# Two blocks of a sample's attention scores, moved to other steps of a prompt round

## The chip, the cores and the metric

The kernel runs on one core of a Trainium2 chip. The time is the device time of one execution in microseconds (us). The core has five engines, each with its own queue of instructions that it works off in order: TensorE (PE) multiplies, VectorE (DVE) and ScalarE (ACT) work on what it leaves in its accumulator banks (PSUM), GpSimd (POOL) and SyncE (SP) mostly start transfers (DMA). They wait for each other by counting semaphores.

## The reference, cut to what matters

One step of a two-layer decoder: a pooling layer with a mixture of experts, then an attention layer (shared keys and values, a forget gate) with a mixture of experts. The step serves a prompt of 512 + 16 rows and 8 samples of 4 new rows, each with 2048 cached rows in 16 pages. The change lies in the attention, where a sample's scores run over its cached pages:

```
k_past = cache_k[page_table].reshape(n_s, past_len, N_HEADS, HEAD_DIM)
v_past = cache_v[page_table].reshape(n_s, past_len, N_HEADS, HEAD_DIM)
...
s_past = einsum('nqhd,nkhd->nhqk', q, k_past) * ATTN_SCALE
s_past = s_past + cq - c_past.transpose(0, 2, 1)[:, :, None, :]
...
p = softmax(concatenate([s_past, s_new], axis=-1), axis=-1)
out = einsum('nhqk,nkhd->nqhd', p[..., :past], v_past)
...
hp = hp + op.reshape(hp.shape) @ w_o[j]
```

The prompt's own attention is the usual one, causal, over 16 heads and 528 rows.

## The kernel before, in words

The attention is written as 8 rounds, one for each sample i. A round is a list of numbered steps, and every engine's program walks through the same steps: the tables of step numbers (`QK`, `HI`, `K0`, ...) set where in its queue an engine finds each piece. Beside a sample's attention, rounds 0 to 3 carry the projections of queries, keys and values, and rounds 4 to 7, the **prompt's rounds**, carry the prompt's attention: 32 steps, 8 for each of four heads. Only `PromptTicks`, the table of rounds 4 to 7, is touched.

*A sample's part of a prompt round.* The keys of a sample lie in two units (`KU[0]`, `KU[1]`, 16 pages of half the heads each). VectorE transposes a unit in place, eight pieces of 128 x 1024 (line 2433): unit 0 of the next sample at steps `K0` (15 to 30 of the round before), unit 1 at steps `K1`. The scores (function `qk`, line 1492) come in four parts of 32 products, parts 0 and 1 from unit 0, parts 2 and 3 from unit 1; each product is 32 rows deep and 512 keys wide, and all four parts add up in banks 0 to 3. Parts stand at the four steps of `QK`. Part 0 waits for the eight transposed pieces (`kt_done0`) and for the scores of the new rows (`sn_ready`, line 2473). After part 1, and after part 3, `qk_done` is raised. After that come maximum, exponential, transposes of the probabilities (line 1507) and the values in four chunks of four pages (line 1395): chunk 0 at step 27 of its own round, chunks 1, 2 and 3 at steps 2, 10 and 18 of the next.

*The prompt's part.* A head has three score steps S (steps 0, 3, 5 of its 8; line 1433), after each of which VectorE takes the maximum (line 2483), ScalarE the exponential (line 1902) and VectorE the scaling (line 2499); three transpose steps T (steps 4, 7, 9; lines 1442 and 1444), copied out by ScalarE (lines 1915 to 1919); and two value steps V (steps 6 and 10; line 1456), copied out by ScalarE (lines 1927 to 1932). The last T and V of a head thus stand at steps 1 and 2 of the next head. The first score step of a head uses the bank out of which ScalarE copies the value step 6 of the head before.

*SyncE's queue in a round* (function `attention_loads`, lines 684, 679, 692): wait for `qk_done` of unit 0, then load unit 0 of the next sample (16 loads of 256 KB); wait for value chunk 2 of the sample before, then load chunk 0 (4 of 512 KB); wait for `qk_done` of unit 1, then load unit 1 of the next sample; wait for the scores, then load the next bias rows; wait for chunk 3 of the sample before, then load chunk 1; wait for chunk 0, load chunk 2; wait for chunk 1, load chunk 3. GpSimd stages a head's queries, keys and values in small loads.

At one step the order on TensorE is: a score part, a value chunk, the sample's transposes, then the prompt's own step:

```
                for n in range(T.N):
                    if n in T.QK:
                        qk(T.QK.index(n))
                    if value_chunk(i, n):
                        values(*value_chunk(i, n))
                    ...
                    else:
                        prompt(i, n)
```

Of the kernel before, what the change touches and what calls it, by code (L numbers as in the profile page):

```python
# [73 lines left out]
class ProjectTicks:  # L74
# [6 lines left out]
    N = 39  # L81
    QK = (0, 2, 16, 18)
    HI = (6, 10)
# [11 lines left out]
class FirstTicks(ProjectTicks):  # L95
    N = 45
    QK = (3, 5, 22, 24)
    SCORE = (25, 26)
# [12 lines left out]
class PromptTicks:  # L111
# [2 lines left out]
    S = (0, 3, 5)  # L114
    T = (4, 7, GROUPS + 1)
    V = (6, GROUPS + 2)
    QK = (6, 8, 14, 16)
    MID = 2
    HI = (10, 18)
    OB, OT = 20, 26  # L120
# [13 lines left out]
def value_chunk(i, n):  # L134

    T = ticks(i)
    if i > PHASE and n == T.MID:
        return i - 1, 1
    if i and n in T.HI:
        return i - 1, 2 + T.HI.index(n)  # L140
    if n in T.LO:
        return i, T.LO.index(n)
    return None
# [148 lines left out]
def build(nc, A, O):  # L292

    ctx = ExitStack()
    with ctx:
# [679 lines left out]
        def _(pe):  # L975
# [498 lines left out]
            def attention(i):  # L1474

                def qk(part):

                    h, s2 = part // 2, part % 2
                    if s2 == 0:
                        pe.wait_ge(sem(f"kt_done{h}"), 8 * (i + 1))  # L1480
                        if h == 0:
                            if i:
                                pe.wait_ge(sem("sn_ready"), i + 1)
                            else:
                                pe.wait_ge(sem("qb_ready"), 1)
                            after(pe, sem("ptt_ready"), 5 * i)
                    for e in range(2):
                        for a in range(4):
                            lo = 2 * (4 * s2 + a) + e
                            for x in range(4):  # L1490
                                rows = slice(32 * x, 32 * x + 32)
                                mm = pe.matmul(PS[32 * a:32 * a + 32, x, :], QB32[rows, 16 * h + lo, :], KU[h][rows, :, 32 * lo:32 * lo + 32],  # L1492
                                               start=(part == 0 and e == 0), stop=(part == 3 and e == 1),
                                               tile_position=(32 * x, 32 * a), skip_group_check=True)
                    if s2:
                        mm.then_inc(sem("qk_done"), 1)
# [14 lines left out]
# [4 lines that stand above are left out]
# [1206 lines left out]
```

## Time and profile before

| | |
|---|---|
| three runs | 1407.0, 1410.33, 1413.3 us; median 1410.33 |
| the profiled execution | 1410.16 us, of which 1408.1 us span from the first instruction to the last |
| TensorE busy | 1292.0 us (92%), mean granted clock 0.94 |
| VectorE, ScalarE, GpSimd busy | 513.0, 309.1, 168.8 us |
| DMA | 437.00 MB, mean 310 GB/s |
| the prompt's rounds | from 728.14 to 987.70 us |

TensorE's clock has two levels here, granted clock 1.00 (2.4 GHz) and 0.50 (1.2 GHz); a mean in between tells how long each stood. In the rows below a time in brackets is the idle time of the engine just before the row, with what ended it. `x64` at the scores are two records for each of 32 products.

### The profile page before, as it was taken

To read this page: it belongs to the slowest core of one execution; us is meant where nothing else is said; L and a number is where in the kernel's file an instruction comes from. 1 tells how busy PE (TensorE), PEld (TensorE's weight loads), DVE (VectorE), ACT (ScalarE), POOL (GpSimd) and SP (SyncE) were. 2 spreads that over 40 slices of the span, in tenths; PEclk is the share of its full clock that TensorE was granted. 3 is DMA by queue.
4 is the path that set the end of the run, shared out by engine and by line. 5 is a ranking of instruction groups with operands and counts; after the bars stand their busy time and mean duration, and the time that the engine had idled before them with its cause. 6 is when DMAs were issued, how large, how long until landed. Compare 5 with 4: busy or idle time off the path is not lost.

```text
span 1408.1 us, 36243 instructions
## 1 busy us (share of the span) xinstructions
PE 1292.0 (92%) x15268; PEld 976.8 (69%) x15268; DVE 513.0 (36%) x1323; ACT 309.1 (22%) x767; POOL 168.8 (12%) x202
## 2 busy tenths in 40 slices
PE   6979999999897999999989799979998799999996
PEld 5869999998545767667665455545446799999983
DVE  3740000000275636464655556664026200000005
ACT  2201111111141131414145353535011011111110
POOL 3110000010202111121211111211000100000003
PEclk9969999999988999999999787989998799999999
DMA  8959999998998799899988797976273599999986
GB/s 280 384 179 364 387 389 391 389 391 336 335 361 277 229 319 344 293 345 306 347 275 291 261 314 243 332 235 227 109 283 142 204 375 385 391 390 390 390 320 209
DMA packets 147222, 437.00 MB, mean 310 GB/s; under 512 B 20711, under 2 KB 51304, under 8 KB 138270
## 3 DMA queue, kind: packets, MB, share of 16 engines
q1 hardware_dynamic: 99494, 367.58, 70.6%
q10 hardware_dynamic: 37296, 38.09, 8.3%
q0 software_dynamic: 10320, 29.79, 6.7%
q8 instruction: 76, 1.25, 0.4%
q14 instruction: 36, 0.29, 0.1%
HBM read 406.32 MB, written 29.44 MB: 309 GB/s over the span
## 4 chain that ended last, share of the span: by engine, by line
PE 64%; issue 12%; DMA 7%; DVE 6%; SPq 4%; ACT 4%; ACTq 1%; POOL 1%; DVEq 0%; POOLq 0%
PE PS L1102 12%; PE PS L1106 11%; PE PS L1355 9%; PE PS L1134 6%; PE PS L1139 6%; PE PS L1492 5%; PE PS L1024 3%; DMA W<-in_cache_v 3%; PE PS L1395 3%; SPq L684 2%; PE PS L1433 2%; PE PS L1456 2%; DMA KV<-in_cache_k 1%; PE PS L1117 1%; PE PS L1442 1%
## 5 line engine op out<-in xcount | busy, mean ns | idle before, releaser
L1106 PE MATMUL PS<-W,KV 128*32 128x128 f32 x3072 | 345.5, 275 | 0.0
L1102 PE MATMUL PS<-W,KV 128*32 128x384 f32 x3072 | 342.2, 491 | 3.2 <-DVE KV L2054 3.2
L1106 PEld LDWEIGHTS PS<-W,KV 128*32 128x32 f32 x3072 | 337.7, 111 | 2.2
L2294 DVE TENSOR_TENSOR KV<-KV,PS 128x384 f32<-128x384 f32 x32 | 17.7, 554 | 482.8 <-PE PS L1120 426.7
L1355 PE MATMUL PS<-W 128*128 128x256 f32 x768 | 177.6, 385 | 0.7 <-ACT KV L1764 0.7
L1355 PEld LDWEIGHTS PS<-W 128*128 128x128 f32 x768 | 143.9, 192 | 31.4 <-issue 11.1
L1134 PE MATMUL PS<-W,KV 128*32 128x384 f32 x1440 | 162.2, 488 | 0.0
L1139 PE MATMUL PS<-W,KV 128*32 128x256 f32 x960 | 162.2, 327 | 0.0
L2433 DVE STREAM_TRANSPOSE KV<-KV 128x1024 f32<-128x1024 f32 x128 | 155.5, 1230 | 8.1 <-DMA KV<-in_cache_k 8.0
L1102 PEld LDWEIGHTS PS<-W,KV 128*32 128x32 f32 x3072 | 150.8, 110 | 4.5 <-DVE KV L2054 4.1
L1139 PEld LDWEIGHTS PS<-W,KV 128*32 128x32 f32 x960 | 95.6, 109 | 14.4
L1395 PE MATMUL PS<-W 128*32 128x256 f32 x1024 | 77.0, 443 | 14.5 <-DMA W<-in_cache_v 11.4
L1134 PEld LDWEIGHTS PS<-W,KV 128*32 128x32 f32 x1440 | 67.9, 109 | 22.3 <-issue 19.1
L1492 PE MATMUL PS<-KV,W 32*32 32x512 f32 x2048 | 79.3, 633 | 1.1 <-DVE KV L2433 1.1
L933 POOL TENSOR_TENSOR W<-W,gains 128x2048 f32<-128x2048 f32 x12 | 43.3, 3608 | 260.0 <-DMA W<-in_w_kvf 201.0
L1395 PEld LDWEIGHTS PS<-W 128*32 128x32 f32 x1024 | 37.7, 123 | 42.1 <-issue 27.5
L1675 ACT ACTIVATE KV<-PS 128x768 f32<-128x768 f32 x30 | 24.4, 812 | 186.1 <-PE PS L1139 186.1
L1024 PE MATMUL PS<-C,KV 96*128 96x96 f32 (+1 forms) x288 | 44.0, 301 | 21.9 <-DMA KV<-xs,IDX 11.5
L1433 PE MATMUL PS<-W 65*128 65x144 f32 (+2 forms) x192 | 55.1, 403 | 5.7 <-ACT W L1928 5.7
L1551 PE MATMUL PS<-KV,W 128*128 128x512 f32 x128 | 57.7, 610 | 2.2 <-DVE H L2666 1.8
L1902 ACT ACTIVATE W<-PS,W 128x144 f32<-128x144 f32 (+4 forms) x80 | 38.2, 484 | 88.7 <-DVE W L2483 88.6
L1024 PEld LDWEIGHTS PS<-C,KV 96*128 96x128 f32 (+1 forms) x288 | 37.2, 206 | 25.8 <-DMA KV<-xs,IDX 11.7
(305 smaller groups left out, 1449.8 us busy)
## 6 DMA issues: line engine op xcount, KB each, us to landing
W<-in_w_gate SPq DMA_DIRECT2D x32, 2048.0 KB, 14.5
W<-in_w_up SPq DMA_DIRECT2D x32, 2048.0 KB, 15.7
W<-in_w_down SPq DMA_DIRECT2D x32, 2048.0 KB
KV<-in_cache_k SPq DMA_DIRECT2D x256, 256.0 KB, 5.4
W<-in_cache_v SPq DMA_DIRECT2D x128, 512.0 KB, 8.2
yd<-KV ACTq DMA_DIRECT2D x30, 288.0 KB, 8.0
W<-in_w_kvf SPq DMA_DIRECT2D x4, 2048.0 KB, 18.2
W<-in_w_kvf ACTq DMA_DIRECT2D x8, 1024.0 KB, 7.8
```

Source lines behind the costliest of these rows:

```text
L933: pool.tensor_tensor(WB[j % 2], WB[j % 2], g, ALU.mult).then_inc(sem("wb_ready"), 1)
L1024: mm = pe.transpose(PS[:, bank + k // 4, (k % 4) * P:(k % 4) * P + r], s, ident[0:r, 0:r])
L1102: pe.matmul(PS[32 * q:32 * q + 32, bank, 0:WIDE], x, w[:, k, 0:WIDE], start=(k == 0), stop=(k == KC - 1), tile_position=(0, 32 * q), skip_ ...
L1106: mm = pe.matmul(PS[CAP:P, bank, P * q:P * q + P], x, w[:, k, WIDE:FF], start=(k == 0 and q == 0), stop=(k == KC - 1), tile_position=(0, C ...
L1134: pe.matmul(PS[32 * q:32 * q + 32, 5 + n, 0:WIDE], h, w[:, f, n * WIDE:n * WIDE + WIDE], start=(f == 0), stop=(f == FC - 1), tile_position ...
L1139: mm = pe.matmul(PS[CAP:P, b, at:at + n], h, w[:, f, rest + lo:rest + lo + n], start=(f == 0 and at == 0), stop=(f == FC - 1), tile_positi ...
L1355: mm = pe.matmul(PS[:, b, 0:GW], XTP[:, k, t * P:t * P + P], WB[j % 2][:, k, :], start=(k == 0), stop=(k == KC - 1))
L1395: mm = pe.matmul(PS[32 * a:32 * a + 32, 5, 256:512], PTT[:, CH * ch + g, 32 * a:32 * a + 32], v, start=(g == 0), stop=(g == CH - 1 and not ...
L1433: mm = pe.matmul(PS[0:r, bank, at:at + k1 - k0], q[:, lo:hi], kt[:, k0:k1], start=True, stop=True)
L1492: mm = pe.matmul(PS[32 * a:32 * a + 32, x, :], QB32[rows, 16 * h + lo, :], KU[h][rows, :, 32 * lo:32 * lo + 32], start=(part == 0 and e == ...
L1551: mm = pe.matmul(PS[0:r, 2 * (t % 2) + n, :], OTS[:, k, t * P:t * P + r], w[n][:, k, :], start=(k == 0), stop=(k == HP - 1))
L2433: dve.transpose(pages, pages).then_inc(sem(f"kt_done{h}"), 1)
```

## The change

The scores' parts 0 and 1 (the first key unit) of the prompt's rounds stand at steps 1 and 3, in place of steps 6 and 8. Parts 2 and 3 stay at 14 and 16.

```
@@ -114,7 +114,7 @@
     S = (0, 3, 5)
     T = (4, 7, GROUPS + 1)
     V = (6, GROUPS + 2)
-    QK = (6, 8, 14, 16)
+    QK = (1, 3, 14, 16)
     MID = 2
     HI = (10, 18)
     OB, OT = 20, 26
```

The order of instructions differs on TensorE alone. Its queue at the start of round 4, the first of the prompt's rounds, from the end of the first score step (line 1433, 16x16) on; line 1492 are a sample's scores. Before:

```order
L1433 MATMUL PS<-W 16x16
L1433 MATMUL PS<-W 128x400
L1444 MATMUL PS<-C,W 16x128 x2
L1444 MATMUL PS<-C,W 16x16
L1442 MATMUL PS<-C,W 128x128 x3
L1433 MATMUL PS<-W 128x512
L1433 MATMUL PS<-W 128x16
L1492 MATMUL PS<-KV,W 32x512 x32
L1456 MATMUL PS<-W 64x144
L1456 MATMUL PS<-W 64x128 x4
L1442 MATMUL PS<-C,W 128x128 x4
L1492 MATMUL PS<-KV,W 32x512 x32
```

The same place after the change:

```order
L1433 MATMUL PS<-W 16x16
L1492 MATMUL PS<-KV,W 32x512 x64
L1433 MATMUL PS<-W 128x400
L1444 MATMUL PS<-C,W 16x128 x2
L1444 MATMUL PS<-C,W 16x16
L1442 MATMUL PS<-C,W 128x128 x3
L1433 MATMUL PS<-W 128x512
L1433 MATMUL PS<-W 128x16
L1456 MATMUL PS<-W 64x144
L1456 MATMUL PS<-W 64x128 x4
L1442 MATMUL PS<-C,W 128x128 x4
L1433 MATMUL PS<-W 128x144
```

Both parts now stand between the first score step and the second; the value step (line 1456) follows the third score step directly, and the next head's first score step (128x144) follows the transposes.

TensorE's queue at the start of round 5, and of rounds 6 and 7 in the same way; line 1395 is value chunk 1 of the sample before, the lines 1442, 1444 and 1456 ahead of the second score step (128x400) are the end of the head before. Before:

```order
L1433 MATMUL PS<-W 16x16
L1442 MATMUL PS<-C,W 128x128 x4
L1444 MATMUL PS<-C,W 16x128
L1395 MATMUL PS<-W 32x256 x16
L1456 MATMUL PS<-W 64x128 x9
L1433 MATMUL PS<-W 128x400
```

After:

```order
L1433 MATMUL PS<-W 16x16
L1492 MATMUL PS<-KV,W 32x512 x32
L1442 MATMUL PS<-C,W 128x128 x4
L1444 MATMUL PS<-C,W 16x128
L1395 MATMUL PS<-W 32x256 x16
L1456 MATMUL PS<-W 64x128 x9
L1492 MATMUL PS<-KV,W 32x512 x32
L1433 MATMUL PS<-W 128x400
```

Part 0 stands ahead of the value chunk and of the transposes of the head before, part 1 behind them.

## Rows read from the trace of the kernel before

**Rows 1.** Windows, the four prompt rounds: stretch, length, TensorE busy, clock, DMA share, GB/s.

```profile
728.14:788.09 59.95, 52.52 (x618) 0.91 0.94 305
788.09:859.55 71.46, 62.67 (x669) 0.79 0.85 285
859.55:921.17 61.62, 56.60 (x670) 0.92 0.86 278
921.17:987.70 66.53, 56.47 (x653) 0.87 0.68 236
```

**Rows 2.** Waits of TensorE, 728 to 990: total us, times, longest.

```profile
PE PS L1395 <- DMA W<-in_cache_v: 11.4, 2, 6.4
PE PS L1433 <- ACT W L1928: 5.7, 6, 1.5
```

**Rows 3.** Order in time, TensorE, start of round 4: start, length, instructions.

```profile
728.14 1.99 PE L1433 MATMUL PS<-W 65*128 65x144 f32 x8
732.55 0.54 PE L1444 MATMUL PS<-C,W 128*16 128x128 f32 x6 [2.43 <-DVE W L2499]
...
735.49 4.08 PE L1492 MATMUL PS<-KV,W 32*32 32x512 f32 x64
...
741.35 2.35 PE L1492 MATMUL PS<-KV,W 32*32 32x512 f32 x64
743.63 1.12 PE L1433 MATMUL PS<-W 65*128 65x144 f32 x6
```

**Rows 4.** Order in time, TensorE, start of round 5.

```profile
788.09 1.90 PE L1433 MATMUL PS<-W 65*128 65x144 f32 x6 [1.54 <-ACT W L1928]
...
796.63 3.64 PE L1395 MATMUL PS<-W 128*32 128x256 f32 x32 [5.06 <-DMA W<-in_cache_v]
...
802.23 0.94 PE L1433 MATMUL PS<-W 65*128 65x400 f32 x2
...
805.04 2.35 PE L1492 MATMUL PS<-KV,W 32*32 32x512 f32 x64
...
811.16 1.12 PE L1433 MATMUL PS<-W 65*128 65x144 f32 x6
```

**Rows 5.** Order in time, TensorE, starts of rounds 6 and 7.

```profile
859.55 1.78 PE L1433 MATMUL PS<-W 65*128 65x144 f32 x6 [1.54 <-ACT W L1928]
...
931.02 3.64 PE L1395 MATMUL PS<-W 128*32 128x256 f32 x32 [6.37 <-DMA W<-in_cache_v]
...
944.97 1.12 PE L1433 MATMUL PS<-W 65*128 65x144 f32 x6
```

**Rows 6.** Chain that ended last, 720 to 1000: start, length, what.

```profile
775.94 20.56 DMA W<-in_cache_v
...
911.69 19.19 DMA W<-in_cache_v
```

**Rows 7.** Windows of 2 us, columns as in rows 1.

```profile
742.00:744.00 2.00, 2.00 (x61) 1.00 0.05 12
...
876.00:878.00 2.00, 2.00 (x40) 1.00 0.06 18
```

**Rows 8.** Order in time, SyncE: the loads of unit 0 in round 4.

```profile
744.25 9.79 SPq L684 DMA_DIRECT2D KV<-in_cache_k  x16
```

**Rows 9.** Order in time: TensorE in the last head, ScalarE in round 5.

```profile
985.66 1.02 PE L1456 MATMUL PS<-W 16*64 16x144 f32 x10 [0.29 <-ACT W L1917]
...
806.17 0.70 ACT L1902 ACTIVATE W<-PS,W 128x528 f32<-128x528 f32 x1 [0.93 <-DVE W L2483]
...
808.70 0.28 ACT L1928 ACTIVATE W<-PS 64x128 f32<-64x128 f32 x1
```

**Rows 10.** Order in time, VectorE: the new rows' scores, start of round 5.

```profile
789.27 0.15 DVE L2473 CUSTOM_DVE_ANT_0 W<-PS,C 128x32 f32<-128x32 f32 x1
```

**Rows 11.** Windows from a round's step 22 to its end, rounds 5 and 4, columns as in rows 1.

```profile
834.56:859.55 24.99, 22.09 (x146) 0.66 1.00 326
767.03:788.09 21.06, 16.88 (x147) 0.92 1.05 329
```

More of the change, by code:

```diff
@@ L116 @@
     V = (6, GROUPS + 2)
-    QK = (6, 8, 14, 16)
+    QK = (1, 3, 14, 16)
     MID = 2
```

## The prediction

> **What bounds the kernel now.** I read four views, from the coarse one to the fine one. First the windows of the four prompt rounds, the only ones that the change touches [rows 1]: they last 59.95, 71.46, 61.62 and 66.53 us, and TensorE is busy for 52.52 to 62.67 us of each while VectorE, ScalarE and the DMA all stay below that. So TensorE sets the pace, in two ways: by waiting, and by running at half of its clock after it has waited (mean granted clock 0.79 in the second round, 0.91 and 0.92 in others). Then the waits of TensorE in this stretch [rows 2]: 11.4 us in two waits for a chunk of cached values, and 5.7 us in six waits of the first score step of a head for ScalarE. Third the order in time, for where these waits stand. In the first prompt round TensorE stands idle for 2.43 us, since the first head's transposes need a softmax that has just begun, and then runs at half speed: a score part of 32 products takes 4.08 us instead of 2.35 [rows 3]. In the second it waits 5.06 us at step 2 for chunk 1 of the values, in the fourth 6.37 us [rows 4, 5]. Last the chain that ended last: it enters these two waits by the landing of chunk 1's last load, 20.56 and 19.19 us after its issue [rows 6]. That load stands in SyncE's queue behind both key units, chunk 0 and the bias rows of the same round; the queue runs dry just before it is allowed to fetch the next keys: the DMA share is 0.05 in 742 to 744 and 0.06 in 876 to 878 us, and the keys of the first gap are issued from 744.25 us [rows 7, 8]. What allows it is the semaphore of the second score part, which the change moves.
>
> **The change, part by part.** Nothing is added or removed: in each of four rounds two blocks of 32 products move on TensorE's queue from steps 6 and 8 to steps 1 and 3. No row moves on any other engine. What moves with them is the signal that the key buffer may be overwritten, and so 16 key loads per round.
>
> (a) First prompt round. At full clock a score part takes 743.63 - 741.35 = 2.28 us [rows 3]. From the first score step (728.14) to the next head's (743.63) it is 15.49 us now. After: 1.1 us of that first step (as the same step's 1.12 us in the row at 743.63), 2 x 2.28 us of scores while the softmax runs, and then the way from step 3 to step 8. That way is 811.16 - 802.23 = 8.93 us in the second round at full clock [rows 4], with both parts in it; without them 4.37 us (2.81 to the score part at 805.04, 1.56 of value product and transposes behind it), plus the waits that the parts covered. Two of those I can size. The value product at step 6 waits for ScalarE's copy of the transposes; where no scores stand before it, in the last head of all, that wait is 0.29 us [rows 9]. The next head's first score step waits until ScalarE has copied out that value product: ScalarE is free at 806.17 + 0.70 + 0.19 of accumulator reading, two copies of 0.28 us follow [rows 9], so 807.65 with the signal, while TensorE would arrive at 805.04 + 0.29 + 1.56 = 806.9: 0.75 us. So 5.4 us. The sum is 1.1 + 4.56 + 5.4 = 11.05: 4.4 us less, half of it the covered 2.43 us and half the low clock after it.
>
> (b) Second round. It begins 4.4 us earlier, at 783.7. Its first step still waits for ScalarE and stands at half clock, as now [rows 4]: 1.8 us, the score part 4.0 [rows 3], the old head's transposes 1.7 (796.63 less its wait of 5.06 is 791.57, 1.7 after the first step's end). TensorE reaches the values at 791.2, where before it reached them at 791.57. The values: the keys are now signalled at 734 and not at 743.7, so the queue goes on without the gap of some 4 us around 743 [rows 7, 8]; everything behind them in it is gated by TensorE steps that are themselves 4.4 us earlier. So chunk 1 lands at 796.5 - 4 = 792.5, and of the 5.06 us of wait 1.3 remain. Then 2.4 us of values at full clock (half of 3.64 and a start, an estimate), 1.5 of the old head's value product (2.0 now, up to 802.23, partly at half clock), 2.28 of scores: step 3 begins at 798.7, step 8 at 804.1 against 811.16. That is 7.0 us less in all. If the clock has not come back by 792.5, this is 1.8 us worse; both ends stay in the range.
>
> (c) Third round. It had no DMA wait at step 2 (there are but the two) [rows 2]. The two waits of (a) cost 1.05 us, a shorter lead at step 2 perhaps 0.2: 5.8 us less remain.
>
> (d) Fourth round. TensorE comes to step 2 at 921.17 - 5.8 + 7.5 = 922.9. The key loads start 6.5 us earlier (the gap at 876 to 878 is gone, 1.5 to 2.5 us, and what precedes it is 4 us earlier), so the chunk lands at 930.9 - 6.5 = 924.4: a wait of 1.5 in place of 6.37. Then 2.4 + 1.5 + 2.3 + 5.4 = 11.6 us to step 8, which stands at 936.0 against 944.97 [rows 5]: 9.0 us less.
>
> After that every load and product of the attention's end and of the last expert layer is gated by TensorE's own progress, so I carry the 9.0 us to the end: 1410.16 - 9.0 = 1401.2 for the profiled execution. The median of the three runs, 1410.33, is 0.2 above that execution; I predict 1401.
>
> **What is hidden, and what if the cover goes.** The scores at step 1 need the last transposed keys and the mask scores of VectorE, finished at 789.43 [rows 10], while the step's own products end at 789.9 [rows 4]: no wait, and 0.3 us per round if that step ran at full clock. The per-head pieces that GpSimd stages are signalled by step 5 and used at step 16: 11 of 32 steps of a 60 us round, some 20 us, of which 4.6 go; nothing waits for them now [rows 2]. A gain is bounded by the waits that can go, 2.43 + 5.06 + 6.37 and some 6 us of half clock: 20 us; a loss by what newly uncovered waits set off.
>
> **One rule against the change.** In the rows, the steps that waited 1.54 us, at 788.09 and 859.55, run at half clock (1.90 and 1.78 us for what takes 1.12 at 743.63) [rows 3 to 5], while the one that waited 0.29 us keeps full clock [rows 9]; the new waits at steps 6 to 8 total 1.05 us, in between. The Trainium skill, TensorE: Matmul & The Clock Gate, section "A second HAM failure mode: psum-queue depth-cycling", says that short idles between groups of matmuls, if frequent enough, make the clock swing between its two levels. By that rule each of the four rounds would pay for a low stretch at step 8, the third rival below. The trace bears it out in part: the steps two heads later fell to half clock in the second round (mean 0.66 over the stretch) and hardly in the first (0.92) [rows 11].
>
> **The rivals.** *The transfer does not move.* The chunk that is late is late in its slowest piece, and if that piece is held up by the bias rows and per-head pieces rather than by the keys, it lands at 796.5 and 930.9 whatever the keys do. Then (a)'s 4.4 us and the score part at step 1 vanish into the wait; TensorE leaves it at half clock, and step 8 of the second round stands 2.28 - 1.05 = 1.2 us earlier. About 1409. For it: 20.56 us from issue to landing for one load of 512 KB. Against: the dry queue at 742 to 744.
>
> *More comes back.* The second round's low stretch: from 834.56 to the next round 24.99 us, 21.06 for the same work in the first [rows 11]. If the new phase avoids it, 3.9 us more: 1397.
>
> *The clock falls at steps 6 to 8*, ending on the slow side. Place: the value product and the next head's first score step, no longer behind scores. Price: 3.9 us as in that stretch, in four rounds 15.6; 1401.2 + 15.6 = 1417. It decides from 9.0 / 4 = 2.3 us per round on.
>
> *The order does not do what it says*: the scores at step 1 wait for VectorE or the keys, which then hold up the whole queue of TensorE. 0.3 us per round by the rows above, so 1402 to 1403.
>
> **How the numbers follow.** About 0.5% (7 us) is what this kernel's measurement can tell from no change. Forecast 0.45; more comes back 0.12; transfer does not move 0.2; clock falls 0.17; order 0.06. Faster by over 0.5% is the forecast less its weak end (0.41), all of the second and most of the waits for VectorE: 0.57. Slower by over 0.5% needs the clock rival at 4 us a round or more: 0.1. The rest, 0.33, is within. The forecast's own range is 1396 to 1405 (clock back or not at 792.5, DMA gap of 2.5 to 5 us); the range for all reaches to 1394 for the regained stretch and to 1413, where the transfer rival and the lower half of the clock rival lie.
>
> **What would show it.** Right: in the first prompt round no wait of 2.4 us at the transposes and full clock through it; waits for cached values under 2 us each; key loads issued right behind the preceding chunk with no dry stretch; waits of 0.3 and 0.75 us at steps 6 and 8. Wrong: chunk 1 landing near 796.5 and 930.9 again; a granted clock of 0.5 around step 8; a wait of the step 1 scores for VectorE.

## The result, and the profile after

Four runs of the changed kernel gave 1390.72 to 1394.87 us, median 1393.05, against 1411.82 for the kernel before beside them: 18.8 us less, a ratio of 0.9866 with an interval of 0.9828 to 0.9904. On another chip, later, it was 1394.23 against 1414.24, ratio 0.9871 (0.9833 to 0.9910). So the kernel is faster as forecast, by twice what was forecast, and the time lies 1 us below the low end of the range.

The prompt's rounds of the changed kernel, columns as in [rows 1]:

```profile
729.29:785.47 56.18, 50.85 (x618) 0.94 1.04 338
785.47:846.92 61.45, 55.72 (x670) 0.92 0.93 315
846.92:908.36 61.44, 55.72 (x670) 0.92 0.91 301
908.36:968.23 59.87, 55.48 (x654) 0.92 0.69 244
```

They sum to 238.94 us where [rows 1] sum to 259.56: 20.6 us less. Of this 1.2 us was lost before the first round and 2.7 us behind the last one, so the span is 16.8 us shorter. Rounds 5 to 7 are now alike, with one granted clock of 0.92. What TensorE waits for in the four rounds, in the order of total time:

```profile
PE PS L1433 <- ACT W L1928: 7.1, 8, 1.5
PE PS L1456 <- ACT W L1917: 5.0, 9, 0.9
PE PS L1456 <- ACT W L1919: 4.8, 7, 0.9
```

No row names the cached values any more; in [rows 2] they led with 11.4 us. The first prompt round, TensorE in order of time:

```profile
729.29 1.12 PE L1433 MATMUL PS<-W 65*128 65x144 f32 x6
730.33 4.46 PE L1492 MATMUL PS<-KV,W 32*32 32x512 f32 x128
...
735.59 0.54 PE L1444 MATMUL PS<-C,W 128*16 128x128 f32 x6
...
737.88 1.18 PE L1456 MATMUL PS<-W 16*64 16x144 f32 x10 [0.28 <-ACT W L1917]
...
740.06 1.20 PE L1433 MATMUL PS<-W 65*128 65x144 f32 x6 [0.41 <-ACT W L1928]
```

Both score parts run in 4.46 us at full clock, under the first softmax; the transposes at 735.59 no longer wait, and the two new waits are 0.28 and 0.41 us. The start of the second round:

```profile
785.47 1.89 PE L1433 MATMUL PS<-W 65*128 65x144 f32 x6 [1.53 <-ACT W L1928]
787.28 4.09 PE L1492 MATMUL PS<-KV,W 32*32 32x512 f32 x64
...
792.42 1.89 PE L1395 MATMUL PS<-W 128*32 128x256 f32 x29
...
795.63 2.35 PE L1492 MATMUL PS<-KV,W 32*32 32x512 f32 x64
...
801.07 1.02 PE L1456 MATMUL PS<-W 16*64 16x144 f32 x10 [0.28 <-ACT W L1917]
...
803.25 1.09 PE L1433 MATMUL PS<-W 65*128 65x144 f32 x6 [0.57 <-ACT W L1928]
```

Against [rows 4]: the step that waits 1.53 us is still there, the score part behind it runs at half clock (4.09 us), and the values follow without a wait and at full clock. From the round's start to step 8 it is 17.78 us, 23.07 before. The same distance in the four rounds is now 10.77, 17.78, 17.78 and 17.94 us; before it was 15.49, 23.07, 17.12 and 23.80.

SyncE's loads of the first key unit in round 4, then those of value chunks 1, 2 and 3 (12 loads, the first four are chunk 1):

```profile
735.35 9.91 SPq L684 DMA_DIRECT2D KV<-in_cache_k  x16
...
770.50 26.33 SPq L679 DMA_DIRECT2D W<-in_cache_v  x12
```

The four loads of chunk 1 alone, with the window in which the queue stood dry before ([rows 7]):

```profile
L679 SPq DMA_DIRECT2D W<-in_cache_v x4: 333/333/336, 770.5 to 772.1; - x4
DMA to landing us min/median/max: 4.9/9.6/17.7
```

```profile
742.00:744.00 2.00, 2.00 (x23) 0.50 1.07 305
```

The key loads are issued 6.1 us after the round's start, not 16.1 [rows 8]. In the window in which the queue stood dry it is now full (DMA share 1.07); it runs low later, after chunk 1 has landed (0.21 in 794 to 796 us). The last piece of chunk 1 lands at about 772.1 + 17.7 = 789.8, which is 4.3 us into the second round. Before, it was 775.94 + 20.56 = 796.5, 8.4 us into it [rows 6]. TensorE now needs it 6.7 us into the round, behind a score part; before, it came to the values 3.5 us into it (791.57).

### The profile page after: what moved, and what is told of

Read it like the earlier page. It is cut to its first block, busy times and chain, and to the rows that moved or that the text cites. A ratio compares the mean times of both kernels' runs of the same rounds, so it can differ in the third digit from the quotient of the medians.

```text
span 1391.3 us, 36243 instructions
## 1 busy us (share of the span) xinstructions
PE 1283.8 (92%) x15268; PEld 975.2 (70%) x15268; DVE 516.1 (37%) x1323; ACT 308.4 (22%) x767; POOL 168.5 (12%) x202
## 4 chain that ended last, share of the span: by engine, by line
PE 66%; issue 12%; DVE 8%; ACT 6%; DMA 4%; SPq 2%; ACTq 1%; POOL 1%; DVEq 0%; POOLq 0%
PE PS L1102 12%; PE PS L1106 12%; PE PS L1355 8%; PE PS L1134 6%; PE PS L1492 6%; PE PS L1139 6%; PE PS L1024 3%; PE PS L1395 3%; PE PS L1433 2%; DVE KV L2433 2%; PE PS L1456 1%; PE PS L1016 1%; DVE PS L2483 1%; ACT W L1968 1%; DMA KV<-in_cache_k 1%
## 5 line engine op out<-in xcount | busy, mean ns | idle before, releaser
L2294 DVE TENSOR_TENSOR KV<-KV,PS 128x384 f32<-128x384 f32 x32 | 17.7, 554 | 483.2 <-PE PS L1120 426.7
L1395 PE MATMUL PS<-W 128*32 128x256 f32 x1024 | 67.4, 398 | 3.1 <-DVE wfs L2463 3.0
L1551 PE MATMUL PS<-KV,W 128*128 128x512 f32 x128 | 60.6, 635 | 2.2 <-DVE H L2666 1.8
L854 POOL COPY idc<-IDX 128x1 int32 x28 | 5.2, 185 | 403.9 <-PE PS L1024 403.9
```

Source lines behind the costliest of these rows:

```text
L1395: mm = pe.matmul(PS[32 * a:32 * a + 32, 5, 256:512], PTT[:, CH * ch + g, 32 * a:32 * a + 32], v, start=(g == 0), stop=(g == CH - 1 and not ...
L1551: mm = pe.matmul(PS[0:r, 2 * (t % 2) + n, :], OTS[:, k, t * P:t * P + r], w[n][:, k, :], start=(k == 0), stop=(k == HP - 1))
```

## The experiments

Two theories stood against each other. **A**: the time is the wait for value chunk 1, and it goes since the chunk lands earlier (key loads allowed earlier). **B**: it is the order on TensorE, score parts that stand where it waited. **C**, on the side: part of the difference is a long stretch at half clock, which falls where it falls. Each ratio is to the kernel before on the same chip.

**The kernel before once more.** No edit.

> The kernel before, unchanged, once more. Theories on the 17 to 19 us: A (signal): at the starts of rounds 5 and 7 the value chunk lands early enough because the key loads, allowed from step 3 on, start 6 to 7 us earlier; C (clock phase): about 4 to 5 us of it is round 5's long stretch at half clock from step 22 on (25.0 us there against 21.1 in round 4), which falls where it falls and is not in every execution. Both: waits for cached values of 5 to 6 us at the starts of rounds 5 and 7 again, 1407 to 1416 us. C: the stretch from step 22 of round 5 to its end need not be 25 us again: about 21 us in this execution, or 25 us at another round. Against C: 25 us in round 5 and 21 in rounds 4 and 6 once more.

1408.68 us, ratio 0.9989 (0.9960 to 1.0019). Its rounds and its waits:

```profile
729.97:788.58 58.61, 51.49 (x618) 0.91 0.95 307
788.58:854.51 65.93, 57.04 (x669) 0.87 0.87 288
854.51:919.55 65.04, 53.94 (x669) 0.92 0.87 284
919.55:985.92 66.37, 55.18 (x654) 0.87 0.70 240
```

```profile
PE PS L1395 <- DMA W<-in_cache_v: 18.1, 3, 7.8
```

```profile
862.63 3.64 PE L1395 MATMUL PS<-W 128*32 128x256 f32 x32 [6.12 <-DMA W<-in_cache_v]
```

This is the run that corrects the prediction. The second round has no long stretch at half clock (65.93 us, not 71.46), and the third round waits 6.12 us for its values, where the first profile showed no wait. The two are the same time: the chunk's last piece landed at about the same moment in both (843.0 + 17.8 = 860.8 us there, 843.0 + 19.5 = 862.5 here), but the slow stretch had brought TensorE to the third round only at 859.55 us, against 854.51 here. Rounds 5 and 6 together last 130.97 us here and 133.08 in [rows 1]; C explains 2 us, not 4 to 5. Where no such stretch hides one, the kernel before waits three times, 18.1 us. TensorE's busy time in the four rounds is 217.65 us here and 217.76 in the changed kernel: all of the 17.0 us by which its four rounds are shorter than these is idle time that went.

**The new order with the key loads held back.** SyncE waits for step 7 before it loads the next keys:

```
                 sp.wait_ge(sem("qk_done"), 2 * i + 1)
+                if i >= PHASE:
+                    sp.wait_ge(sem("pu_t"), 3 * HEADS * (i - PHASE) + 2)
```

> The changed order on TensorE, but SyncE's loads of the next sample's first key unit wait until step 7 of the round is done, about where they started before. A (signal): chunk 1 lands some 8 to 9 us after the start of rounds 5 and 7, TensorE comes 6.7 us after it: waits of 1.5 to 3 us for cached values return at both, half clock behind them, and the time is 4 to 8 us over the changed kernel, 1397 to 1401 us. Rival B (cover): the gain is part 0 standing ahead of the value chunk and under the first softmax, the loads are not what counts: within 2 us of the changed kernel, 1391 to 1395 us, no wait for values.

1399.86 us, ratio 0.9921 (0.9887 to 0.9954). TensorE's waits for the values, and the key loads of round 4, which begins at 733.61:

```profile
PE PS L1397 <- DMA W<-in_cache_v: 2.4, 2, 1.8
```

```profile
744.48 10.06 SPq L684 DMA_DIRECT2D KV<-in_cache_k  x16
```

(TensorE's lines stand two lower in this kernel.) The loads start 10.9 us into the round, not where they started before: that was 16.1 us, and 6.1 in the changed kernel. Waits came back, smaller than expected, and the time is 6.8 us over the changed kernel's first median. It was run again beside other kernels:

> The run with the changed order on TensorE and the key loads held until step 7, once more beside the two others. A: the loads are worth 4 to 8 us: 1397 to 1402 us, waits for cached values at some of the rounds 5 to 7. B: 1391 to 1395 us. The first time it was 1399.9 us, with waits of 0.7 and 1.8 us only, so if it is 1397 us or more again, the waits alone do not make it and the half clock behind them has to be looked at.

1403.72 us, ratio 0.9930 (0.9906 to 0.9955), waits of 0.4 and 1.4 us. Both ratios lie 0.5 to 0.6% over those of the changed kernel (0.9866 and 0.9871), though the intervals still touch: the last 5 us of the loads' advance are worth some 8 us. The waits seen are 2 us of that. In this profile the rest stands in one round:

```profile
849.76:920.10 70.34, 64.64 (x670) 0.79 0.89 295
```

A long stretch at half clock again, this time in round 6. Whether the held loads bring it on is open. The 9 to 12 us that these two runs keep are not the order alone, since the loads still start some 5 us sooner in the round than before; the order with the loads at their old place was not run. The score part does cover a wait here, as B has it: the chunk's last piece lands 7.2 to 8.0 us into round 5 and round 6, and TensorE comes to it after 6.2 to 7.0 us, where in the old order it comes after 2.0 to 3.5.

**Part 0 alone moved.** `QK = (1, 8, 14, 16)`, so the signal stays at step 8.

> Part 0 at step 1, part 1 left at step 8 (where it covers the 0.57 us wait of the first score step), so the keys are signalled at step 8 as before. A (signal): round 4's wait of 2.43 us is all but gone, but chunk 1 lands late again in rounds 5 and 7: waits of 1 to 3 us there, 1396 to 1402 us. B (cover): as the changed kernel or up to 2 us below it, 1390 to 1394 us, no wait for values.

1399.87 us, ratio 0.9913 (0.9885 to 0.9941): in A's bounds, outside B's. TensorE's waits for the values:

```profile
PE PS L1395 <- DMA W<-in_cache_v: 3.6, 3, 1.8
```

The chunk is late at all three rounds even with a score part in front of it, if only by 0.9 to 1.8 us. The key loads start 13.6 us into round 4 here, and 12 of the 19 us are kept, so the cover has its part in this run too.

**The new order in round 4 alone.** Rounds 5 to 7 keep (6, 8, 14, 16):

```
-                    if n in T.QK:
-                        qk(T.QK.index(n))
+                    QK = (1, 3, 14, 16) if i == PHASE else T.QK
+                    if n in QK:
+                        qk(QK.index(n))
```

> The changed order in round 4 alone, rounds 5 to 7 as before. A: round 4 lasts 56.2 us in place of 59.95; its key loads start 7 us earlier, so round 5's wait for values falls from 5.06 to 1 us or less although no score part stands ahead of it; the wait of 6.4 us at the start of round 7 stays: 1400 to 1405 us. B: round 4 is 3.8 us shorter, the waits of 5 to 6 us at the starts of both rounds 5 and 7 stay: 1406 to 1409 us. C adds or takes 4 us to either, by where the long stretch at half clock falls.

1403.68 us, ratio 0.9950 (0.9921 to 0.9979). The waits, and the start of round 5, where the old order stands:

```profile
PE PS L1395 <- DMA W<-in_cache_v: 14.4, 2, 7.7
```

```profile
789.94 1.89 PE L1433 MATMUL PS<-W 65*128 65x144 f32 x6 [1.53 <-ACT W L1929]
791.76 1.12 PE L1442 MATMUL PS<-C,W 128*128 128x128 f32 x4
...
793.21 3.54 PE L1395 MATMUL PS<-W 128*32 128x256 f32 x29
```

Round 5's wait is gone with nothing put in front of it: the earlier key loads of round 4 alone did that. B said it would stay. The two later waits, 6.7 and 7.7 us, are as in the kernel before.

**Chunk 1 ahead of the bias rows.** The old order on TensorE; one edit in SyncE's queue:

```
+                if i >= PHASE:
+                    early_values(1)
                 if i < NB - 1:
                     sp.wait_ge(sem("s_ready"), 4 * i + 4)
                     settled(sp)
                     load_bias(i + 1)
-                if i >= PHASE:
-                    early_values(1)
```

> The kernel before, with one edit in SyncE's queue alone: in the prompt's rounds value chunk 1 is loaded ahead of the next bias rows, not behind them. Theory A+ (the late piece of chunk 1 stands behind the bias rows on its ring, in a queue that started late): it lands 5 to 8 us earlier, the waits of 4.2, 6.1 and 7.8 us fall under 3 us each, 1394 to 1402 us. Rival D (the late piece is held up by the per-head pieces or is a slow ring whatever stands ahead): landing and waits within 1.5 us of the kernel before, 1405 to 1413 us.

1393.16 us, ratio 0.9858 (0.9812 to 0.9905); the changed kernel on that chip:

> The changed kernel, unchanged, once more, timed beside the three below on one chip. 1391 to 1396 us, ratio 0.983 to 0.990, no wait for cached values over 0.3 us. If its rounds 5 to 7 show such waits, chunk 1 has no slack there: it landed 4.3, 3.6 and 6.9 us after the round's start in the first profile, and TensorE needs it 6.7 to 7.1 us after it.

1394.23 us, and no wait for cached values in its profile. The run with chunk 1 ahead shows none either. So this edit, which moves nothing on TensorE, is worth as much as the change. The loads of chunk 1 in round 4, with the bias rows now behind them:

```profile
777.09 3.02 SPq L679 DMA_DIRECT2D W<-in_cache_v  x4
780.21 2.64 SPq L692 DMA_DIRECT2D BIAS<-rpd  x4
```

```profile
L679 SPq DMA_DIRECT2D W<-in_cache_v x4: 333/368/1372, 777.1 to 779.7; - x4
DMA to landing us min/median/max: 9.7/11.0/12.5
```

The same four loads in the repeated run of the kernel before, behind the bias rows:

```profile
DMA to landing us min/median/max: 7.3/11.4/19.4
```

The median landing is about what it was, the first load lands later, and the slowest falls from 19.4 there and 20.56 in [rows 6] to 12.5. The last piece is there at 792.2, before round 5 begins at 793.16. What made chunk 1 late was the bias rows in front of it. Its landing was the bound; D fell.

**The change and that edit together.**

> The change and the one edit in SyncE's queue of the run with chunk 1 ahead of the bias rows, together. Theory A (the change's gain is chunk 1 landing before it is needed, save round 4): with chunk 1 early in any case, what is left of the change is round 4's start, 4.3 us less, against 1 us of new waits in each of three rounds: 1 to 3 us below that run, or level with it, 1389 to 1394 us. Rival B (cover: a score part ahead of the value chunk and under the softmax is worth it by itself): the gains add, 8 to 12 us below it, 1381 to 1386 us.

1390.19 us, ratio 0.9849 (0.9823 to 0.9875). Gains of 20 us each would have added up to 40; together they give 23. With chunk 1 early the order of the scores is worth 1 to 3 us at most (1.3 by the ratios, 3.0 by the medians, which come from two chips); the intervals cannot tell that from nothing. It is within what A left to round 4, and B, by which the gains add, falls.

**Two more steps moved on VectorE**, on the changed kernel:

```
-    QUERIES = 27
+    QUERIES = 26
...
-    K0 = (15, 22, 23, 24, 25, 27, 29, 30)
+    K0 = (15, 22, 23, 24, 25, 26, 29, 30)
```

> The changed kernel with two more steps moved on VectorE: the next sample's queries and one piece of its keys stand at step 26, not 27, where VectorE waits for the values, so that they no longer stand between a head's first maximum and its scaling. If these hold up the end of a round, the waits of 0.42 us at the last transposes and 1.53 us at a round's first score step fall to 0 and under 0.7 us, and the round's start need not run at half clock: 1 to 4 us for each of three rounds. Theory A (chunk 1 is needed about when it lands): part of it is lost again to new waits for cached values of 1 to 4 us in rounds 6 and 7: 1384 to 1393 us. Rival: VectorE is not what those steps wait for, waits unchanged, 1391 to 1396 us.

1393.31 us, ratio 0.9847 (0.9808 to 0.9886): 0.3 us over A's range, and level with the changed kernel on that chip. The rival's range holds this time too, so the waits have to decide. The first score step of rounds 5 and 6, and the values of round 6:

```profile
787.39 1.09 PE L1433 MATMUL PS<-W 65*128 65x144 f32 x6 [0.48 <-ACT W L1928]
...
846.50 1.09 PE L1433 MATMUL PS<-W 65*128 65x144 f32 x6 [0.34 <-ACT W L1928]
...
854.61 3.64 PE L1395 MATMUL PS<-W 128*32 128x256 f32 x32 [3.40 <-DMA W<-in_cache_v]
```

The wait of 1.53 us fell to 0.48 and 0.34 and the step runs at full clock, but TensorE then stands before chunk 1: waits of 1.4, 3.4 and 2.6 us. So VectorE was what those steps waited for, and what was won there was lost again to the chunk. In the two profiles of the changed kernel it lands 0.1 to 4 us before TensorE comes to it.

**Both edits on the changed kernel, and both on the old order of scores.**

> The changed kernel with both edits: queries and keys at step 26, and chunk 1 loaded ahead of the bias rows. If chunk 1 limits the run with the two steps moved, it does not here: no wait for cached values over 1 us, 1376 to 1388 us, below that run by 3 to 8 us. If the bias rows do not matter (rival D): within 2 us of it.

> Both edits of the best run (queries and keys at step 26, chunk 1 ahead of the bias rows), but the scores at steps 6 and 8 as before. By theory A the two edits do nearly all of it: 1386 to 1392 us, 1 to 4 us above the best run (1387) for round 4's start. Rival B: 8 us or more above it, 1395 us and over.

1387.06 us, ratio 0.9811 (0.9772 to 0.9850), and 1387.31 us, ratio 0.9822 (0.9797 to 0.9847). These are the fastest medians, some 7 us below the changed kernel (the intervals overlap a little), both within what was expected of them by A, and no difference that the change makes shows between them. The first has no wait for cached values in its profile; the second has two, of 1.7 and 0.5 us:

```profile
PE PS L1395 <- DMA W<-in_cache_v: 2.2, 2, 1.7
```

In the profiles of the two, round 5; the first is of the slowest of its six executions (1397.56 us), the second of the fastest of its five (1379.67):

```profile
790.59:855.55 64.96, 61.77 (x669) 0.82 0.85 292
```

```profile
787.49:843.35 55.86, 51.88 (x669) 1.00 0.98 334
```

The same products take 61.77 us busy in one and 51.88 in the other. The first fell to half clock for long although nothing waited for a load; the second kept full clock.

## Why the prediction was wrong, point by point

- *What bounds the kernel*: that the DMA stays below TensorE is misread. Its share of 0.94 in the first round is 56 us of 59.95, over TensorE's 52.52 [rows 1], and while chunk 1 is loaded it is 1.05 [rows 11]. So the dry gap was not all that set the chunk's landing; what stood ahead of it in a full queue did too.
- *(a), first prompt round*: right. 11.05 us to step 8 predicted, 10.77 measured; the new waits 0.29 and 0.75 predicted, 0.28 and 0.41 here (0.57 in rounds 5 to 7).
- *(b) and (d), the chunk's landing*: right way, too small. I took the dry window of 4 us as the advance of the chunk. Against the round's own start the keys were issued 10 us earlier and the chunk's last piece landed 7.9 us earlier (68.4 to 60.5 us after 728.14 and 729.29). The chunk itself was issued 5.0 us earlier (774.36 to 770.50) and its last load then took 17.7 us to land, not 20.6. The waits of 1.3 and 1.5 us that I left are 0, and the clock is back when the values begin. From the round's start to step 8 I had 20.4 and 20.6 us, measured 17.78 and 17.94: 5.3 us in the two.
- *(c), third round*: this step failed. "It had no DMA wait at step 2 (there are but the two)" is true of the one execution that I read, and not of the kernel: the repeated run waits 6.12 us there. I put this wait at nothing because a single trace showed none, and booked a loss of 1.2 us; against the repeated run the change gains 4.5 us at that place (22.26 us to step 8 there, 17.78 after).
- *More comes back*: against the first profile its 3.9 us came (from step 8 to the end of round 5 it is 43.67 us, 48.39 before), but not by the change: the repeated run of the kernel before has 43.41 there. The slow stretch and the missing wait of (c) were one thing, and I counted them as two.
- *The transfer does not move*: false; it moved by 7.9 us. The reason that I named for it, bias rows in front of the late piece, is right: putting them behind the chunk gives the whole gain without the change. With the bias rows in front, the last load of chunk 1 took 16.1 to 20.6 us to land in the profiles of the kernels before and after; with them behind, 12.5 to 13.8. The Trainium skill, DMA: Bandwidth & Descriptors, section "Queues, rings and completion order", says that one copy is split over up to 16 rings, each of which is worked off in its own order. No run here shows single rings, so by what path the bias rows delay the last load stays open.
- *The clock falls at steps 6 to 8*: not in rounds 5 to 7, where the granted clock stays at 1.00 over both new waits, as in these windows of the changed kernel; in round 4 it did fall, from about 740.6 to 744, which costs some 1.7 us.

```profile
800.00:802.00 2.00, 1.72 (x14) 1.00 1.02 401
802.00:804.00 2.00, 1.43 (x9) 1.00 1.05 349
```

  By the rule that I cited for this rival (the Trainium skill, TensorE: Matmul & The Clock Gate, section "A second HAM failure mode: psum-queue depth-cycling") each round would have paid; three of four did not, and the measurement decides. Nor does a wait of 1.5 us always bring half clock, as I read [rows 3 to 5]: in the repeated run the steps at 854.51 and 919.55 waited 1.53 us each and took 1.09 us, full clock.
- *The order does not do what it says*: false, no wait of line 1492 in the changed kernel's profile.

In sum, against the first profile: the starts of the four rounds give 15.2 us (9.0 predicted), the rest of the rounds 5.4 (0 predicted), and 3.8 are lost ahead of and behind them. Against the repeated run, in which no stretch hides a wait, the starts give 20.3 us (4.3, 4.7, 4.5 and 6.7), and the rest of the rounds loses 3.3. Predicted were 4.4, 2.7, a loss of 1.2, and 3.2. Of the 11 us by which the runs are over that, (c) is 5.7 and the sizes of (b) and (d) are 5.6.

What is shown is that most of the time is the wait for chunk 1. It goes when the chunk lands earlier, with no score part moved in front of it (round 5 of the run with round 4 alone changed, and the run with chunk 1 ahead of the bias rows), and with the chunk early the order of the scores adds nothing that can be told from noise. Where the chunk is late, a score part in front covers most of the wait. How the 19 us of the change divide between the earlier landing and the cover is not shown.

## What to carry to other kernels

When a wait shows in some of several equal rounds and not in others, look at what was late ahead of the round without it before counting it as free; one more trace of the same kernel would have shown three waits, not two. When the last piece of a transfer lands long after the median one, look at what stands in front of it in the same queue: moving the bias rows behind the urgent chunk gave as much as re-ordering TensorE, and the gains do not add, since both remove one wait.

## What the runs showed of the hardware that was not expected

TensorE can stay at half clock for a long time while it is busy nearly throughout. In the first profile of the kernel before, round 5, it did so from about 836 to 853 us:

```profile
840.00:842.00 2.00, 2.00 (x8) 0.50 1.05 317
...
844.00:846.00 2.00, 2.00 (x10) 0.50 1.06 393
...
848.00:850.00 2.00, 2.00 (x22) 0.50 1.08 279
```

At the same steps in the changed kernel the clock was low only from about 829.5 to 833 us. Such stretches show in the profiles of the kernel before (one of two), of one of the two runs with the loads held back, and, three times, of the run with the change and both edits. What brings them on, and what ends them, no run here settles; they make a difference of several us between profiles of one kernel, so a difference between rounds of two single traces counts only where a further trace, or the timed runs, say the same.
